# 35 own weight blocks projected between the thirds of the all-token projections of a hybrid decoder layer

## Chip, cores and metric

One Trainium2 chip; the kernel runs on all 8 cores, each doing its own share of the tokens. The metric is the device time in microseconds of the slowest core.

## What is computed

One layer of a decoder with three branches that read one normalised input, cut to what matters here:

```
h = rmsnorm(x, g_norm)
z = h @ w_in      # -> query latent 384, kv latent 256, rotary key 32, z_a, forget f 1024, qb 1024, i 512, z_b, qc, z_c, gates 3072
o_a = latent attention(q from cq, kv latent, cached pages)
f = lb + (1 - lb) * sigmoid(f_raw)                     # recurrence decays
o_b = rmsnorm(hgrn2_recurrence(silu(qb), 1 - f, log f, i, state))
o_c = cross attention(qc, rmsnorm(mem) @ w_mem_kv)
y = x + (sum_n sigmoid(gate_n) * ((o_n * silu(z_n)) @ w_branch_n)) @ w_out
```

Results are the new tokens, the latents, rotary keys, memory keys and values, and recurrence states.

## The kernel before

Each core owns 128 prompt tokens and 8 new ones (OWN = 136), and needs the keys, values and decays of all tokens up to its own (T = 1032, three spans of 344). Weight blocks are 1024 x 128 (0.5 MB). To keep precision every f32 weight block is split in a rounded high part (ScalarE, a cast to fp32r) and the low rest (a subtraction on VectorE or GpSimd), and a product is high x high + high x low + low x high.

The stages that matter, each an in-order program per engine, with semaphores between them and a barrier at the end of a stage:

- **First stage and value tiles** (0 to 77 us of the profile): tokens and four value blocks are loaded and split; squares are added by GpSimd and VectorE (L429) and summed by TensorE (L517, L521).
- **All-token projections** (called stage B, to 211.7 us). `project(b, first)` (L541) runs 11 blocks in three parts of 24 matmuls (three thirds; two for the rotary key block): latents, rotary key, then the 8 heads of the forget gate. Per head VectorE scales the product (L457), ScalarE takes the sigmoid, VectorE makes decays (L459 to L466), TensorE turns them (`turn`, L551) and forms the head's state (`state`, L558), one or two heads later. GpSimd splits the big blocks (L484), six high and six low buffers deep. At the end come three latent-query blocks in plain f32 (L565), turn and state of the last head, and a copy.
- **Own-token stage** (called stage C, 229.8 to 392.5 us). 56 blocks of weights in a ring of five loads and four split buffers: 48 own blocks (recurrence query, memory query, branch gates, merge gates; L1052 for 8 high matmuls of 272 columns, L1059 for 8 low ones of 136 columns in bf16) and 8 memory blocks (L1071, L1074, L1078, 256 columns). ScalarE casts each (L232); GpSimd takes the low part of even blocks, VectorE of odd ones (L236). Blocks go in groups of two; VectorE sums a group out of PSUM (L920), ScalarE activates it, GpSimd multiplies (L912).
- Order on TensorE in stage C: groups 1 to 6, memory groups 7 to 10 with the memory's and the latents' square sums (L1086, L1092), then one own group with the turned memory values (L1102), then the eight **levels** of the recurrence (`level`, L1130 and L1133), one own group after each; own keys turned (L1144), four own groups with the heads of the recurrence output (`head`, L1149 to L1163) between them, output squares (L1177), four more own groups. A level is 8 or 16 small matmuls; then VectorE multiplies keys and queries by block decays (L1000 to L1002; L996 in level 0), which the next level's matmuls wait for, and copies the product under a mask into the attention matrix (L1009). VectorE takes the next level's update only after that level's matmuls.
- The next stages (latent keys and values, from 392.5; attention over prompt and gathered pages, from 428.7; merge and output) are not touched except for where buffers lie and when query and key weights are loaded.

The order of a level and its group on VectorE before, in the kernel's words: `level products; updates; masked copy; summed(g); low(g)`.

Of the kernel before, what the change touches and what calls it, by code (L numbers as in the profile page):

```python
# [35 lines left out]
T = PRE + OWN  # L36
# [25 lines left out]
LEAD = GROUPS[0][1]  # L62
FIRST = [sum(n for _, n in GROUPS[:i]) for i in range(len(GROUPS) + 1)]

# [16 lines left out]
def build(nc, x_t, mem_t, x_own, w_all, w_own, w_mem, w_uq, w_uk, w_ukt, w_uv, w_branch, w_out, vectors,  # L81
# [3 lines left out]
    with ctx:  # L85
# [60 lines left out]
        branchGate = keep.take(12, OWN)  # L146
        mergeBlocks = keep.take(3 * DC, OWN)
        mergeGate = mergeBlocks.rearrange("p (d n) t -> p d n t", n=3)
        qcT = keep.take(HC, OWN)
        cqT = keep.take(QC, OWN)  # L150
        oT = keep.take(12, OWN)
        mkT = keep.take(HC, M)
        mvN = keep.take(2, BW)
        after_keep = keep.at

        rec = Arena(after_keep, WORDS)
        hOwn = rec.take(DC, OWN)
        hBf = sb[:, after_keep:after_keep + DC * OWN // 2].bitcast(BF16).rearrange("p (c t) -> p c t", c=DC)
# [14 lines left out]

        RAW, SPLIT = 3, 6
        work = Arena(early, after_keep)
        raw = [rounded(f"raw_weights{i}", work.at + DC * 128 * i, DC, 128, F32) for i in range(RAW)]
        work.at += RAW * DC * 128
        sig = [work.take(T) for _ in range(2)]
        runs = [work.take(PRE + 1) for _ in range(2)]
        kNat = [work.take(PT, 128) for _ in range(2)]  # L180
        lbt = work.take(6, HB)
        square = sig
        squareSum = Arena(work.at - 6 * HB - 2 * PRE, after_keep).take(T)
        rstd = kpeT
        rstdN = work.take(PT + 2)
        assert x_at + DC * T <= after_rec
        xT = [rounded(f"tokens{c}", x_at + c * T, 1, T, F32)[:, 0, :] for c in range(DC)]
        at = after_rec
        hHigh = [rounded(f"h_high{c}", at + c * T, 1, T)[:, 0, :] for c in range(DC)]
        hLow = [rounded(f"h_low{c}", at + (DC + c) * T, 1, T)[:, 0, :] for c in range(DC)]  # L190
        at += 2 * DC * T
        wHighAll = rounded("weights_high", at, SPLIT * DC, 128)
        wLowAll = rounded("weights_low", at + SPLIT * DC * 128, SPLIT * DC, 128)
        after_split = at + 2 * SPLIT * DC * 128
        wHigh = [wHighAll[:, DC * i:DC * i + DC, :] for i in range(SPLIT)]
        wLow = [wLowAll[:, DC * i:DC * i + DC, :] for i in range(SPLIT)]
        assert after_split <= WORDS - DC * 128

        RING = 5
        RING_AFTER = [None] + [ALL_BLOCKS - SPLIT + i // 2 for i in range(RING - 1)]  # L200
        high_at, low_at = after_split - 2 * SPLIT * DC * 128, after_split - SPLIT * DC * 128
        ring_at = [WORDS - DC * 128]
        ring_at += [(high_at, low_at)[(i - 1) % 2] + DC * 128 * (RING_AFTER[i] % SPLIT) for i in range(1, RING)]
        ring = [Arena(x, x + DC * 128).take(DC, 128) for x in ring_at]

        PARTS = 4
        hParts = rounded("own_h_parts", after_rec, DC, 2 * OWN)
        at = after_rec + DC * 2 * OWN
        ownHigh = [rounded(f"own_weights_high{i}", at + DC * 128 * i, DC, 128) for i in range(PARTS)]
        after_parts = at + PARTS * DC * 128  # L210
        low_parts_at = high_at + DC * 128 * (SPLIT - 1)
        ownLow = [rounded(f"own_weights_low{i}", low_parts_at + DC * 64 * i, DC, 128, BF16) for i in range(PARTS)]
        MEMORY_GROUPS = [g for g, (kind, _) in enumerate(GROUPS) if kind in ("memory key", "memory value")]
        BEFORE_MEMORY, MEMORY_BLOCKS = FIRST[MEMORY_GROUPS[0]] - LEAD, 2 * HC
        AFTER_MEMORY = MEMORY_GROUPS[-1] + 1

        def by_pool(k):

            return k % 2 == 0
# [6 lines left out]

        def own_high(act, k):

            act.wait_ge(s_w[k % RING], 16 * (k // RING + 1))
            if k >= PARTS:  # L230
                act.wait_ge(s_used, k - PARTS + 1)
            nc.scalar.copy(ownHigh[k % PARTS], ring[k % RING]).then_inc(s_ohi, 1)  # L232

        def own_low(eng, engine, k):
            eng.wait_ge(s_ohi, k + 1)
            engine.tensor_tensor(ownLow[k % PARTS], ring[k % RING], ownHigh[k % PARTS].bitcast(F32), ALU.subtract)\  # L236
                .then_inc(s_olp if by_pool(k) else s_olv, 1)
        VALUE_BANK = (3, 4, 5, 6, 7)
# [4 lines left out]
        B_LAT, B_KR, B_F = 4, 4 + KVC, 5 + KVC  # L243

        def wait_slot(eng, b):

            if B_LAT <= b - SPLIT:
                eng.wait_ge(s_bp, b - SPLIT - B_LAT + 1)
            elif b >= SPLIT:
                eng.wait_ge(s_vp, PT + 2)  # L250
# [11 lines left out]
        s_hl = sem("h_low_ready")  # L262
        s_wl = sem("value_weights_split")
        s_bw = [sem(f"weights_loaded{i}") for i in range(RAW)]
        s_bh = sem("weights_rounded")
# [1866 lines left out]
```

## Time and profile before

| | us |
|---|---|
| time, median of 3 runs (lowest, highest) | 573.27 (571.08, 573.96) |
| span of the profiled execution (slowest core, core 1) | 572.4 |
| spans of the eight cores | 552.8 to 572.4 |
| TensorE busy | 504.7 (88%) |
| VectorE, ScalarE, GpSimd busy | 313.1, 209.0, 177.0 |

The profiled execution has no time of its own beside its span. Busy shares are means over stages with different limits, so what a moved block costs is read stage by stage: from windows of the span, and from the timeline of single instructions in them.

### The profile page before, as it was taken

The page shows a single profiled execution, that of the slowest core. Times are in us where ns is not written, and L with a number is a line of the kernel's source. Part 1 is how long each engine was busy: PE and PEld are TensorE (multiplying, and loading weights), DVE is VectorE, ACT ScalarE, POOL GpSimd, SP SyncE. Part 2 cuts the span into 40 slices and gives each one's busy share as a digit, 9 for nine tenths or more (in the row PEclk, how much of TensorE's full clock was granted, in tenths as well). Part 3 has the DMA queues.
Part 4 walks back from the last instruction along what each step waited for, and adds up shares of the span by engine and source line. Part 5 has one row for each costly group of instructions (what it writes and reads, how often), then busy time and mean ns, then how long its engine had stood idle before and what let it go on. Part 6 is the DMA issues. An engine that isn't in the chain of part 4 may idle for free. (4 is left out here: it accounts for less than half of the span.)

```text
span 572.4 us, 8598 instructions; the slowest of 8 cores (552.8 to 572.4 us)
## 1 busy us (share of the span) xinstructions
PE 504.7 (88%) x3633; PEld 448.7 (78%) x3633; DVE 313.1 (55%) x373; ACT 209.0 (37%) x311; POOL 177.0 (31%) x107
## 2 busy tenths in 40 slices
PE   4879999999999997869988899998997299999965
PEld 2658899999999997758878798898973267768964
DVE  3895100455344345699999967388705165332733
ACT  4843030211111114476662435375434042321442
POOL 0660042322000003583678734252007300000830
PEclk9987999999999998988997979998999599999978
DMA  8840023202210000797565545466308900900601
GB/s 208 281 138 6 1 74 110 75 11 100 74 74 0 1 1 0 227 261 234 172 220 170 200 143 194 143 219 163 115 0 248 333 9 1 330 2 13 248 0 41
DMA packets 23768, 69.32 MB, mean 121 GB/s; under 512 B 3153, under 2 KB 5489, under 8 KB 23601
## 3 DMA queue, kind: packets, MB, share of 16 engines
q1 hardware_dynamic: 22034, 63.53, 34.7%
q0 software_dynamic: 1408, 4.72, 2.6%
q8 instruction: 29, 0.48, 0.4%
q10 hardware_dynamic: 288, 0.52, 0.2%
q14 instruction: 9, 0.07, 0.0%
HBM read 65.42 MB, written 2.29 MB: 118 GB/s over the span
## 5 line engine op out<-in xcount | busy, mean ns | idle before, releaser
L236 POOL TENSOR_TENSOR own_weights_low<-sb,own_weights_high 128x1024 bf16<-128x1024 f32 x28 | 70.4, 2514 | 63.2 <-ACT own_weights_high L232 55.1
L232 ACT CAST own_weights_high<-sb 128x1024 fp32r<-128x1024 f32 x56 | 57.3, 1045 | 45.3 <-PE ps L1059 36.2
L1052 PE MATMUL ps<-own_h_parts,own_weights_high 128*128 128x272 f32 x384 | 64.1, 312 | 6.2 <-DVE sb L920 4.0
L1052 PEld LDWEIGHTS ps<-own_h_parts,own_weights_high 128*128 128x128 f32 x384 | 54.4, 202 | 7.8 <-DVE sb L920 4.7
L236 DVE TENSOR_TENSOR own_weights_low<-sb,own_weights_high 128x1024 bf16<-128x1024 f32 x28 | 51.0, 1825 | 15.7 <-ACT own_weights_high L232 8.5
L541 PE MATMUL ps<-h_high,weights_high 128*128 128x344 f32 x264 | 44.0, 322 | 0.6 <-DVE sb L457 0.6
L541 PE MATMUL ps<-h_low,weights_high 128*128 128x344 f32 x264 | 43.5, 320 | 0.0
L541 PEld LDWEIGHTS ps<-h_high,weights_high 128*128 128x128 f32 x264 | 41.7, 188 | 0.9 <-DVE sb L457 0.8
L541 PEld LDWEIGHTS ps<-h_low,weights_high 128*128 128x128 f32 x264 | 42.0, 188 | 0.0
L379 ACT ACTIVATE sb<-sb 128x1032 f32<-128x1032 f32 x8 | 8.5, 1066 | 88.4 <-DVE sb L457 88.4
L484 POOL TENSOR_TENSOR weights_low<-raw_weights,weights_high 128x1024 fp32r<-128x1024 f32 x10 | 28.2, 2834 | 37.7 <-ACT weights_high L326 37.7
L541 PE MATMUL ps<-h_high,weights_low 128*128 128x344 f32 x240 | 39.6, 321 | 0.0
L541 PEld LDWEIGHTS ps<-h_high,weights_low 128*128 128x128 f32 x240 | 38.2, 188 | 0.0
L457 DVE TENSOR_TENSOR sb<-ps,sb 128x1032 f32<-128x1032 f32 x8 | 9.9, 1233 | 48.7 <-PE ps L541 48.7
L1059 PE MATMUL ps<-sb,own_weights_low 128*128 128x136 bf16 x384 | 32.7, 231 | 2.1 <-POOL own_weights_low L236 1.5
L1956 POOL TENSOR_TENSOR sb<-sb 128x136 f32<-128x136 f32 x8 | 4.7, 585 | 80.1 <-DVE sb L1974 80.1
L1059 PEld LDWEIGHTS ps<-sb,own_weights_low 128*128 128x128 bf16 x384 | 23.9, 102 | 6.1 <-POOL own_weights_low L236 2.1
L486 POOL TENSOR_TENSOR own_h_parts<-sb,own_h_parts 128x1088 fp32r<-128x1088 f32 x1 | 3.3, 3282 | 78.0 <-ACT own_h_parts L386 78.0
L494 PE MATMUL ps<-weights_high,h_high 128*128 128x512 f32 x72 | 21.0, 428 | 6.6 <-ACT weights_high L339 6.6
L920 DVE TENSOR_REDUCE sb<-ps 128x272 f32<-128x544 f32 x23 | 16.5, 715 | 16.5 <-PE ps L1059 16.4
L443 DVE TENSOR_TENSOR sb<-ps,sb 128x1032 f32<-128x1032 f32 x2 | 2.5, 1234 | 40.2 <-PE ps L541 40.2
L1420 PE MATMUL ps<-sb 128*128 128x136 f32 x192 | 23.5, 282 | 0.3 <-PEq L1696 0.3
(317 smaller groups left out, 1028.3 us busy)
## 6 DMA issues: line engine op xcount, KB each, us to landing
sb<-w_own SPq DMA_DIRECT2D x48, 512.0 KB, 4.6
raw_weights<-w_all SPq DMA_DIRECT2D x14, 512.0 KB, 4.0
sb<-w_branch SPq DMA_DIRECT2D x24, 256.0 KB, 5.5
sb<-w_mem SPq DMA_DIRECT2D x8, 512.0 KB, 6.7
sb<-w_out SPq DMA_DIRECT2D x8, 512.0 KB, 7.0
tokens<-x_t SPq DMA_DIRECT2D x7, 516.0 KB, 11.3
raw_weights<-w_own SPq DMA_DIRECT2D x3, 512.0 KB, 3.6
sb<-w_uq SPq DMA_DIRECT2D x3, 512.0 KB, 6.7
```

The lines of the kernel that those rows point to most:

```text
L232: nc.scalar.copy(ownHigh[k % PARTS], ring[k % RING]).then_inc(s_ohi, 1)
L236: engine.tensor_tensor(ownLow[k % PARTS], ring[k % RING], ownHigh[k % PARTS].bitcast(F32), ALU.subtract)\
L379: nc.scalar.activation(sig[h % 2], sig[h % 2], ACT.Sigmoid).then_inc(s_sg, 1)
L457: nc.vector.tensor_tensor(spans_of(f), three(0 if h else 3), spans_of(rstd), ALU.mult).then_inc(s_be, 1)
L484: nc.gpsimd.tensor_tensor(wLow[b % SPLIT], raw[b % RAW], high, ALU.subtract).then_inc(s_bl, 1)
L494: return nc.tensor.matmul(bank(VALUE_BANK[i % 5]), x[c][:, t0:t0 + 128], flat(w[:, 4 * c:4 * c + 4, :]), start=start, stop=stop)
L541: mm = nc.tensor.matmul(bank(first + s, n=SPAN), w[:, c, :], x[c][:, SPAN * s:SPAN * s + SPAN], start=part == 0 and c == 0, stop=part == l ...
L920: nc.vector.tensor_reduce(group_out(g), group_parts(g), AX.X, ALU.add).then_inc(s_gs, 1)
L1052: nc.tensor.matmul(out, ownHigh[k % PARTS][:, c, :], hParts[:, c, :], start=c == 0, stop=False, skip_group_check=True)
L1059: mm = nc.tensor.matmul(out[:, 0:OWN], ownLow[k % PARTS][:, c, :], hBf[:, c, :], start=False, stop=c == DC - 1, skip_group_check=True)
L1420: mm = nc.tensor.matmul(branch_view(d)[:, n, :], wb[BRANCHES * d + n][:, k, :], oT[:, 4 * n + k, :], start=k == 0, stop=k == 3, skip_group ...
L1956: nc.gpsimd.tensor_tensor(yT[:, d, :], term[d % 2][:, 0, :], term[d % 2][:, 1, :], ALU.add).then_inc(s_ya, 1)
```

## The change

- `GROUPS` is reordered: latent query (now split in high and low like the others), recurrence query, memory query, branch gates and four merge groups come first. They are `EARLY` = 35 blocks; 59 blocks in all, of which 8 are memory.
- Between the parts of the all-token projections (`STEPS`, 32 of them) TensorE runs 29 own blocks, at most one after each part; five more stand before the last head's turn and one before its state. All early groups share one pair of PSUM banks.
- VectorE makes every low part (`by_pool` is False). Split buffers of own blocks are three deep; the big blocks have a single high and a single low buffer and two raw ones.
- In the own-token stage: two own groups, levels 0 and 1 at once, then memory blocks one by one between the levels, then the other own groups. The latents' and the query's square sums come before level 0; their roots (ScalarE) are waited for by it.

```
-GROUPS = [("latent query", 3)] + [("recurrence query", 2)] * 4 + [("memory query", 2)] * 2
-GROUPS += [("memory key", 2)] * 2 + [("memory value", 2)] * 2
-GROUPS += [("branch gate", 2)] * 6 + [("merge gate", 2)] * 12
+GROUPS = [("latent query", 2), ("latent query", 1)] + [("recurrence query", 2)] * 4 + [("memory query", 2)] * 2
+GROUPS += [("branch gate", 2)] * 6 + [("merge gate", 2)] * 4
+EARLY_GROUPS = len(GROUPS)
+GROUPS += [("merge gate", 2)] * 2 + [("memory key", 2)] * 2 + [("memory value", 2)] * 2 + [("merge gate", 2)] * 6
...
-            return k % 2 == 0
+            return False
...
+        def own_block(pe, k):
+            g = max(g for g in range(len(GROUPS)) if FIRST[g] <= k)
+            if k == FIRST[g] and g:
+                pe.wait_ge(s_gs, g if g <= EARLY_GROUPS else g - 1)
+            out = bank(group_bank(g) + k - FIRST[g], n=2 * OWN)
+            pe.wait_ge(s_ohi, k + 1)
+            for c in range(DC):
+                nc.tensor.matmul(out, ownHigh[k % IN_USE][:, c, :], hParts[:, c, :], start=c == 0, stop=False,
+                                 skip_group_check=True)
+            wait_low(pe, k)
...
+        STEPS = [(b, p) for b in range(B_LAT, ALL_BLOCKS) for p in range(2 if b == B_KR else 3)]
+        LAST_FILL = (5, 1)
+        SPREAD = EARLY - sum(LAST_FILL)
+
+        def own_after(i):
+
+            return range(SPREAD * i // len(STEPS), SPREAD * (i + 1) // len(STEPS))
...
```

VectorE in the projections, after:

```
+                for i, (b, p) in enumerate(STEPS):
+                    h = b - B_F
+                    if p == 2 and h >= 0:
+                        keep_floor(h)
+                    elif p == 2:
+                        keep_latent(b)
+                    elif p == 1 and b == B_KR:
+                        keep_rotary()
+                    blocks(own_after(i))
+                    if p == 2 and h >= 0:
+                        decay(h)
+                blocks(BEFORE_TURN)
+                blocks(BEFORE_STATE)
```

SyncE, ScalarE and TensorE at the start of the own-token stage, after (`high_of(g)` casts the blocks three behind those of group g; block 38 is the second of group G0+1, block 39 the first memory block):

```
+                sp.dma_start(memT, mem_t).then_inc(s_mem, 16)
+                sp.dma_start(levels, c_levels).then_inc(s_lev, 16)
+                sp.dma_start(kcos[0:64, :], c_kcos).then_inc(s_kcos, 16)
+                load_own(sp, EARLY + IN_USE)
+                load_own(sp, EARLY + IN_USE + 1)
...
+                high_of(G0)
+                activate_group(act, G0)
+                act.wait_ge(s_mem, 16)
+                for c in range(DC):
+                    nc.scalar.activation(memHigh[:, c, :], memT[:, c, :], ACT.Copy, scale=vec[:, V_MEM + c:V_MEM + c + 1]).then_inc(s_mh, 1)
+                    if c == 3:
+                        act.wait_ge(s_sum2, 1)
+                        nc.scalar.activation(rstdQ, bank(3, n=OWN), ACT.Sqrt, scale=1.0 / QL, bias=epsilon).then_inc(s_root2, 1)
+                        act.wait_ge(s_sum2, 2)
+                        nc.scalar.activation(spans_of(rstdKv), three(0), ACT.Sqrt, scale=1.0 / KVL, bias=epsilon).then_inc(s_root2, 1)
...
+                group(G0)
+                feature_sums()
+                group(G0 + 1)
+                level(0)
+                level(1)
+                memory_block(BEFORE_MEMORY)
+                level(2)
+                memory_block(BEFORE_MEMORY + 1)
+                level(3)
+                memory_sums()
```

VectorE in the own-token stage, after, from its first own group to level 4:

```
+                group(G0)
+                for c in range(DC):
+                    dve.wait_ge(s_mh, c + 1)
+                    nc.vector.scalar_tensor_tensor(memLow[c], memT[:, c, :], vec[:, V_MEM + c:V_MEM + c + 1], memHigh[:, c, :].bitcast(F32),
+                                                   ALU.mult, ALU.subtract).then_inc(s_ml, 1)
+                nc.vector.tensor_copy(flat(memBf), flat(memHigh).bitcast(F32)).then_inc(s_mb, 1)
+                dve.wait_ge(s_lev, 16)
+                dve.wait_ge(s_zero, 4)
+                group(G0 + 1)
+                level(0)
+                dve.wait_ge(s_root2, 2)
+                latent_scale(0)
+                level(1)
+                latent_scale(1)
+                dve.wait_ge(s_sqm, 1)
...
+                low(BEFORE_MEMORY)
+                level(2)
+                low(BEFORE_MEMORY + 1)
+                latent_scale(2)
+                level(3)
+                dve.wait_ge(s_rootm, 1)
+                chain.link(nc.vector.reciprocal(rstdM, rstdM))
+                memory_kept(MEMORY_GROUPS[0])
+                low(BEFORE_MEMORY + 2)
+                level(4)
```

## Rows read from the trace of the kernel before

**Rows 1.** The cores: span and mean granted clock of TensorE.
```profile
core 1: 572.4 us, clock 0.942
core 2: 561.4 us, clock 0.954
```

**Rows 2.** Waits of all engines, core 1, from 440 to 458 us.
```profile
DVE sb L1551 <- remote: 15.1, 1, 15.1
```

**Rows 3.** Windows of core 1: length, busy per engine (instructions), granted clock, DMA share, GB/s.
```profile
77.15:211.70 134.55, 133.99 (x883) 133.69 (x882) 49.25 (x47) 23.00 (x24) 23.73 (x9) 1.00 0.17 56
...
229.80:262.00 32.20, 24.93 (x210) 22.87 (x211) 26.73 (x21) 17.47 (x27) 20.09 (x10) 0.89 0.85 254
```

**Rows 4.** Timeline at the end of the own-token stage: start, duration, engine, line.
```profile
392.53 1.70 PE L1343 MATMUL ps<-sb 128*128 128x136 f32 x11 [1.97 <-PEq L770]
```

**Rows 5.** Timeline, two own blocks in a row (8 high matmuls each).
```profile
377.72 1.25 PE L1052 MATMUL ps<-own_h_parts,own_weights_high 128*128 128x272 f32 x8
...
379.26 1.25 PE L1052 MATMUL ps<-own_h_parts,own_weights_high 128*128 128x272 f32 x8
```

**Rows 6.** Timeline, two thirds of an all-token block.
```profile
88.76 3.96 PE L541 MATMUL ps<-h_high,weights_high 128*128 128x344 f32 x24
...
92.55 3.96 PE L541 MATMUL ps<-h_low,weights_high 128*128 128x344 f32 x24
```

**Rows 7.** Timeline, the last head's turn, behind its decay.
```profile
222.88 1.64 PE L551 MATMUL ps<-sb 128*128 128x128 f32 x7 [3.47 <-DVE sb L466]
```

**Rows 8.** Timeline, decays of a head beside GpSimd's split.
```profile
122.75 4.09 POOL L484 TENSOR_TENSOR weights_low<-raw_weights,weights_high 128x1024 fp32r<-128x1024 f32 x1 [11.24 <-ACT weights_high L326]
...
124.68 2.25 DVE L462 COPY sb<-sb 128x136 f32<-128x136 f32 x1
```

**Rows 9.** One split alone (timeline), then groups by line in stage C: count, busy, mean ns, idle before.
```profile
237.14 1.21 DVE L236 TENSOR_TENSOR own_weights_low<-sb,own_weights_high 128x1024 bf16<-128x1024 f32 x1
...
L232 ACT CAST own_weights_high<-sb 128x1024 fp32r<-128x1024 f32 x52 | 53.3, 1045 | 45.3 <-PE ps L1059 36.2 <-DMA sb<-w_own 7.8 <-PE ps L1078 1.2
...
L236 DVE TENSOR_TENSOR own_weights_low<-sb,own_weights_high 128x1024 bf16<-128x1024 f32 x28 | 51.0, 1825 | 15.7 <-ACT own_weights_high L232 8.5 <-PEq L288 7.0
...
L920 DVE TENSOR_REDUCE sb<-ps 128x272 f32<-128x544 f32 x23 | 16.5, 715 | 16.5 <-PE ps L1059 16.4
```

**Rows 10.** One line's instructions: duration ns min/median/max, first and last start.
```profile
L429 DVE TENSOR_TENSOR sb<-sb x2: 1233/2325/3417, 37.3 to 40.9; 128x1032 f32<-128x1032 f32 x2
```

**Rows 11.** Timeline, two memory blocks in a row (their first 8 matmuls).
```profile
271.39 1.20 PE L1071 MATMUL ps<-memory_high,own_weights_high 128*128 128x256 f32 x8
...
274.19 1.20 PE L1071 MATMUL ps<-memory_high,own_weights_high 128*128 128x256 f32 x8
```

**Rows 12.** Timeline, matmuls at either clock: levels, and an own block after a wait.
```profile
254.38 2.18 PE L1052 MATMUL ps<-own_h_parts,own_weights_high 128*128 128x272 f32 x8 [2.92 <-DVE sb L920]
...
302.60 3.68 PE L1133 MATMUL ps<-sb 128*128 128x64 f32 x16
...
310.86 2.00 PE L1133 MATMUL ps<-sb 128*128 128x64 f32 x16
```

**Rows 13.** Timeline, the first head of the recurrence output.
```profile
354.14 0.38 PE L1163 MATMUL ps<-sb 128*64 128x128 f32 x2
```

**Rows 14.** DMA issues from 229 to 262 us: count, KB each, us to landing.
```profile
sb<-mem_t SPq DMA_DIRECT2D x1, 1024.0 KB, 9.4
```

**Rows 15.** Groups by line, own-token stage: single operations.
```profile
L929 DVE SCALAR_TENSOR_TENSOR memory_low<-sb,memory_high 128x256 fp32r<-128x256 f32 x8 | 9.2, 1190 | 0.0
...
L942 DVE RECIPROCAL sb<-sb 128x344 f32<-128x344 f32 x3 | 6.9, 2292 | 0.0
```

**Rows 16.** Timeline, VectorE's work of a level.
```profile
313.56 1.28 DVE L1000 TENSOR_TENSOR sb<-sb 128x544 f32<-128x544 f32 x1
...
315.89 1.30 DVE L1009 COPY_PREDICATED sb<-sb,ps 128x512 f32<-128x512 int32 x1
...
339.73 0.68 DVE L1000 TENSOR_TENSOR sb<-sb 128x512 f32<-128x512 f32 x1
```

More of the change, by code:

```diff
@@ L171, in build @@
         s_ident = sem("identity_loaded")
[L174 to L183, printed above, removed]
@@ L184, in build @@
-        rstd = kpeT
-        rstdN = work.take(PT + 2)
+        B_LAT, B_KR, B_F = 4, 4 + KVC, 5 + KVC
+        W = DC * 128
         assert x_at + DC * T <= after_rec
         xT = [rounded(f"tokens{c}", x_at + c * T, 1, T, F32)[:, 0, :] for c in range(DC)]
[L188 to L192, printed above, removed]
@@ L202, in build @@
[L202 to L211, printed above, removed]
@@ new lines, in build @@
+        assert early + 8 * W <= early_at
+        work = Arena(early_at, after_keep)
+        lbt = work.take(6, HB)
+        rstdN = work.take(PT + 2)
+        work = Arena(own_at, late_at)
+        square = [work.take(T) for _ in range(2)]
+        squareSum = work.take(T)
+        vRaw = [rounded(f"value_weights{i}", work.at + W * i, DC, 128, F32) for i in range(4)]
+        assert work.at + 4 * W <= late_at
+        rstd = kpeT
+        work = Arena(merge_at + 2 * (EARLY_GROUPS - GROUPS.index(("merge gate", 2))) * OWN, early_at)
@@ L213, in build @@
+        sig = [work.take(T) for _ in range(2)]
+        runs = work.take(PRE + 1)
+        kNat = [work.take(PT, 128) for _ in range(2)]
         MEMORY_GROUPS = [g for g, (kind, _) in enumerate(GROUPS) if kind in ("memory key", "memory value")]
-        BEFORE_MEMORY, MEMORY_BLOCKS = FIRST[MEMORY_GROUPS[0]] - LEAD, 2 * HC
+        BEFORE_MEMORY, MEMORY_BLOCKS = FIRST[MEMORY_GROUPS[0]], 2 * HC
         AFTER_MEMORY = MEMORY_GROUPS[-1] + 1
+        SILU = [g for g, (kind, _) in enumerate(GROUPS) if kind in ("recurrence query", "branch gate")]
@@ new lines, in group_out, with blocks_of, summed @@
+        def group_out(g):
+            kind, n = GROUPS[g]
+            at = sum(m for other, m in GROUPS[:g] if other == kind)
+            return {"latent query": cqT, "recurrence query": qw, "memory query": qcT, "branch gate": branchGate,
+                    "merge gate": mergeBlocks}[kind][:, at:at + n]
+        def blocks_of(g):
+            return range(FIRST[g], FIRST[g + 1])
+        def summed(dve, g):
+            dve.wait_ge(s_used, blocks_of(g)[-1] + 1)
+            nc.vector.tensor_reduce(group_out(g), group_parts(g), AX.X, ALU.add).then_inc(s_gs, 1)
@@ new lines, in activate_group @@
+        def activate_group(act, g):
+            kind = GROUPS[g][0]
+            act.wait_ge(s_gs, g + 1)
+            x = group_out(g)
+            if kind == "memory query":
+                nc.scalar.activation(x, x, ACT.Copy, scale=SCALE_C).then_inc(s_ga, 1)
+            elif kind == "merge gate":
+                nc.scalar.activation(x, x, ACT.Sigmoid).then_inc(s_ga, 1)
+            else:
+                n = SILU.index(g)
+                if n >= 2:
+                    act.wait_ge(s_gp, n - 1)
+                nc.scalar.activation(sigmoids[n % 2], x, ACT.Sigmoid).then_inc(s_ga, 1)
@@ L281, in build @@
         s_hph = sem("own_h_high")
+        s_hpl = sem("own_h_low")
+        s_hb = sem("own_h_in_bf16")
+        stage_b_sems = [s for s in sems if s is not s_out and s is not s_yst]
         s_ohi = sem("own_weights_rounded")
@@ L624, in build @@
         squareQ = work.take(QC, OWN)
+        blockOnes = work.take(128)
+        memory_at = after_h - 6 * W
+        assert work.at <= memory_at
+        memT = Arena(memory_at, after_h).take(DC, M)
+        memHigh = rounded("memory_high", memory_at + 2 * W, DC, M)
+        memLow = [rounded(f"memory_low{c}", memory_at + 4 * W + c * M, 1, M)[:, 0, :] for c in range(DC)]
+        squaresM = flat(memT)
         reused = Arena(reused_at, reused_at + 3 * T)
@@ L865, in _ @@
                     nc.scalar.copy(mvN[:, j, :], bank(2 + j)).then_inc(s_me, 1)
[L866 to L870 removed]
+                activate_group(act, TAIL)
                 act.wait_ge(s_tk, 2)
@@ L1090, in latent_sums, with feature_sums @@
+                def feature_sums():
+                    pe.wait_ge(s_sqq, 1)
+                    for c in range(QC):
+                        mm = nc.tensor.matmul(bank(3, n=OWN), ones, squareQ[:, c, :], start=c == 0, stop=c == QC - 1,
+                                              skip_group_check=True)
+                    mm.then_inc(s_sum2, 1)
                     pe.wait_ge(s_ks, 1)
```

806 lines of the change are left out of this document (383 added, 423 removed).

## The prediction

> **What bounds the kernel now.** I read the cores first: the time is that of the slowest, core 1, whose span is 572.4 us, where core 2 needs 561.4 [rows 1] and the fastest 552.8. That gap opens late: in the attention stage core 1 waits 15.1 us for gathered cache rows [rows 2]. The change leaves that stage alone, so I carry it over. The profiled span lies 0.9 us under the median of the runs, 573.27; the sum below is a difference, put on the median.
>
> Then the windows [rows 3]. From 77.15 to 211.70 us (projections of all tokens, "stage B") TensorE is busy 133.99 of 134.55 us at a granted clock of 1.00, VectorE only 49. A short tail to 229.80 follows. Then comes the own-token stage ("stage C"), until the next stage's first matmul at 392.5 [rows 4]: 162.7 us, with a clock of 0.89 in its first window and VectorE busy 26.7 of 32.2. TensorE is the bound in B; in C it is the longest engine, with holes.
>
> **Moving the blocks.** One own block costs TensorE 1.54 us when its operands are there: the start of its 8 high matmuls to the start of the next block's [rows 5]. A third of an all-token block takes 3.79 us, start to start [rows 6]. 35 blocks leave C and the tail (32 from C, three latent-query blocks from the tail), 28 of them ahead of the end of the last all-token block, 7 in the tail.
>
> Does the cover hold in B? A head now lasts three thirds, 11.4, plus state and turning, 2.5, plus three own blocks, 4.6: 18.5 us. VectorE's share per head: 1.23 to scale (what an operation of that size takes alone, [rows 10]), decays (scale, scan, two copies, difference) 4.3 to 6.4 with the port contended [rows 8], three splits at 1.21 alone [rows 9], one and a half sums at 0.72 [rows 9], together 10.2 to 13. ScalarE has some 7 (three casts at 1.05 [rows 9], one for the big block, sigmoid, copy). Weights are 0.5 MB per 5 us. The tightest place is the group sum behind the decays: the decays end about 9 us after the head's projection, the own block that may need the sum starts at about 13. The big block's single high buffer is refilled (1.05) while the last third, 3.79, runs, its low one during the next two. So I take no wait. The end of the last all-token block moves by 28 x 1.54 = +43.1 us. Bounds: 0 per block besides its matmuls, or 0.2 per block (a handover not hidden), +5.6.
>
> **The tail.** Before: 18.1 us from 211.7 to 229.8, of which 3.5 is the wait for the last decay [rows 7]. After, counted from the end of the last block: own block 1.5, state and turn to 4.0, ScalarE's copy, behind a cast, to 5.1, state to 6.9, two own blocks to 9.9. VectorE's last decay ends at 9.1, so its split and sum let the third go only at 11.5; two run to 14.6; the next sum lets the fifth start at 16.1; turn to 18.5, last block 20.1, state 21.7, copy 22.5, next stage 22.8. That is +4.7. Stage B and tail: +47.8.
>
> **The first stage.** GpSimd now splits one big block there, not two. The second lay over VectorE's first square addition: one took 3.42, the other 1.23 us [rows 10]. The sums of squares are waited for, so this gives 2.2; a cast now ahead of the value evictions takes 0.2 back. -2.0, bounds -2.2 and 0.
>
> **Stage C after.** Content of TensorE: 16 own blocks 24.6; 8 memory blocks at 2.80 [rows 11] 22.4; levels 2.5 for the first four and 2.0 for the others [rows 12], 17.6; 8 heads at 1.5 (352.81 to 354.3) [rows 13], 12; sums and turns 7.3: 84 us. It will not run so densely. In three pieces from the stage's start:
>
> First, to the start of level 1. Two weight blocks are asked for behind 1.8 MB (memory tokens, masks, rotation table). Data flowed at 254 GB/s in this window [rows 3], the memory tokens took 9.4 us to land [rows 14], so I put these blocks at 10.5 and 12.1. ScalarE casts the second until 13.2, then VectorE, alone and in order: its split 1.2, 8 memory low parts at 0.87 to 1.19 [rows 15], a wait of 0.7 (ScalarE has a table load and two roots between the fourth and the fifth), the cast of memory 1.2, sum 0.7, two splits 2.4, the level's product 1.2, its masked copy 1.4. That is 29.2. TensorE, with 11.7 us of work ahead of level 1, stands still.
>
> Second, to VectorE's update behind level 4. Before, a level's update of 544 and 272 columns ran 1.21, 0.64 and 0.35 us apart and its masked copy of 512 columns 1.30; the late levels' products and copies take 0.68 each [rows 16]. So levels 1 to 3 cost 3.1+1.4, 2.3+1.4, 2.2+0.8 and level 4's update 1.5. A reciprocal of 344 columns took 2.29 [rows 15], so one of 256 takes 1.7 and one of 136 some 0.95. With three of the first and one of the second, the memory squares 2.4, three splits, and a kept group 0.7 the queue holds 28.1. To this the wait for level 1, 1.9 (after such a hole 16 matmuls took 3.68, not 2.00 [rows 12]), and GpSimd's two products over the latents' 1032 columns, which hold the port against VectorE as its split did in [rows 8], 1.8. It ends at 61.0.
>
> Third, TensorE leads: level 5, memory block, 0.6 wait, level 6, block, level 7, two blocks, own block: 80.3; values turned, own block, 2.3 wait (ScalarE's copies stand behind the cast of a block that waits for this own block), keys turned, two own blocks, four heads, two blocks, four heads, two blocks: 108.1. Wait for the output's squares 2.4, sums 1.2, root 0.8; then VectorE's four reciprocals of 136 columns with a split and a sum between, two products: 120.9; next stage at 121.5.
>
> 162.7 - 121.5 = -41.2. Ends: 84 plus the wait before level 1, 17.5, and the 4.7 near the end, 106, if all else hides; 129, if the DMA comes as late as it did once in the old stage (these tokens alone, 1 MB, took those 9.4 us) and GpSimd's products cost their length.
>
> A rule is weighed here. After a wait of 2.92 us the next 8 matmuls took 2.18 us, not 1.25 [rows 12]. The Trainium skill, TensorE: Matmul & The Clock Gate (What's actually happening), has TensorE at 1.2 GHz after idling and at 2.4 once busy. By the rows I charge levels 1 and 3 with 1.7 us each. Were each of the six holes charged so, the sum would be some 7 us higher.
>
> **Sum:** -2.0 + 47.8 - 41.2 = +4.6 us: 577.9, say 578.
>
> **The rivals.** *The levels hide (faster).* Place: the start of C. If weights 38 and 39 land by 6 us and VectorE's memory parts do not stand before level 0, the front loses 8 us, the middle 3: C is 110, the time 567. It decides from C under 117. For it: VectorE's splits no longer meet GpSimd's (1.21 against a mean of 1.83 [rows 9]). Against: VectorE's queue order is fixed and its terms are rows. *Stage B's cover fails (slower by more).* VectorE meets GpSimd's split (4.09 when they overlap, [rows 8]) and products; decays end 3 us later, the sum is late and TensorE waits about 1 us per head, and thereafter pays 0.2 per block: +8 + 5: 590. *The last stage's wait goes.* Cores reach the gathers in another order; core 1's 15 us and core 3's are gone, core 2 (561.4, [rows 1]) leads: 561.4 + 4.6 + 0.9 = 567. *No change of order matters:* C gives what B takes, 573.
>
> **Numbers.** Forecast (C 117.5 to 127, 574 to 583) 0.50; levels hide 0.17; cover fails 0.13; last wait goes 0.10; even 0.10. 0.5% is 2.9 us (570.4 to 576.1), about what a measurement can tell. Faster: 0.17 + 0.10 less a little = 0.25. Same: 0.10 + the lower fourth of the forecast = 0.23. Slower 0.52. The range 567 to 587 leaves out most of "cover fails" and the far end of "levels hide".
>
> **What would show it.** Right: thirds of 3.79 us and own blocks of 1.54 between them, no TensorE wait in the eight heads; last all-token block's end near 253; C's start near 275.5; in C a TensorE hole of 5 us or more before level 0 and another before level 1, VectorE busy almost without a break from 14 to 60 us of C, C about 121 long. Wrong: TensorE waits for VectorE's sum or split in the heads; level 1 before 22 us of C; gathered rows waited for on no core.

## The result and the profile after

The changed kernel takes 580.92 us (median of 20 runs), the kernel before 572.46 us beside it (median of 20). The ratio is 1.0112, 95% interval 1.0085 to 1.0139: 6.4 us slower. Executions in which one half of the chip runs at a lower clock are left out of every ratio here, which is why it is less than the two medians give.

The cores first: the time is that of core 3 now, whose span is 576.0 us; core 1, the slowest before [rows 1], stands beside it.

```profile
core 1: 575.4 us, clock 0.941
core 3: 576.0 us, clock 0.931
```

Then the windows of core 3 (columns as in [rows 3]): stage B, the tail, the first two stretches of stage C, its last 41 us.

```profile
75.10:252.00 176.90, 176.57 (x1329) 174.64 (x1328) 89.05 (x90) 57.90 (x65) 36.62 (x20) 1.00 0.36 105
252.00:275.00 23.00, 17.76 (x170) 16.62 (x168) 16.37 (x17) 12.12 (x15) 0.00 (x0) 1.00 0.37 115
275.30:305.00 29.70, 17.75 (x132) 16.04 (x133) 16.88 (x24) 17.95 (x24) 3.02 (x2) 0.67 0.78 236
305.00:335.00 30.00, 27.57 (x226) 25.99 (x226) 27.80 (x34) 6.99 (x7) 5.87 (x2) 0.87 0.18 55
355.00:396.00 41.00, 38.97 (x268) 33.80 (x266) 15.91 (x20) 14.44 (x18) 0.00 (x0) 0.77 0.34 114
```

Stage B is as dense as it was [rows 3]: TensorE waits 0.3 us in all in 177. Its inside, from the timeline (start, duration, engine, line): two thirds with an own block between.

```profile
242.87 4.02 PE L702 MATMUL ps<-h_low,weights_high 128*128 128x344 f32 x24
246.73 1.17 PE L324 MATMUL ps<-own_h_parts,own_weights_high 128*128 128x272 f32 x8
247.74 0.65 PE L328 MATMUL ps<-sb,own_weights_low 128*128 128x136 bf16 x8
248.19 4.02 PE L702 MATMUL ps<-h_high,weights_low 128*128 128x344 f32 x24
```

246.73 - 242.87 is 3.86 us for the third (3.79 before, [rows 6]), 248.19 - 246.73 is 1.46 for the own block (1.54, [rows 5]).

TensorE's longer waits in the tail and in stage C, but for those at the barriers between stages, stand in brackets at the end of a line:

```profile
257.03 1.78 PE L721 MATMUL ps<-sb 128*128 128x64 f32 x14 [1.00 <-ACT sb L490]
...
263.44 1.27 PE L324 MATMUL ps<-own_h_parts,own_weights_high 128*128 128x272 f32 x8 [1.54 <-DVE sb L297]
...
268.28 1.26 PE L324 MATMUL ps<-own_h_parts,own_weights_high 128*128 128x272 f32 x8 [1.55 <-DVE sb L297]
...
288.20 1.67 PE L324 MATMUL ps<-own_h_parts,own_weights_high 128*128 128x272 f32 x8 [4.11 <-ACT own_weights_high L267]
294.05 0.55 PE L1184 MATMUL ps<-sb 128*8 128x8 f32 x16 [3.25 <-ACT sb L949]
302.84 0.55 PE L1184 MATMUL ps<-sb 128*8 128x8 f32 x16 [4.53 <-DVE sb L1039]
...
353.94 0.45 PE L1214 MATMUL ps<-sb 128*128 128x128 f32 x1 [2.25 <-ACT sb L968]
...
387.57 1.96 PE L1250 MATMUL ps<-sb 128*128 128x272 f32 x4 [2.03 <-ACT sb L978]
...
400.06 2.38 PE L1417 MATMUL ps<-sb 128*128 128x136 f32 x15 [3.58 <-PEq L901]
```

Up to here it is the predicted picture. The last heads and what follows are not. The seventh head's last line, the eighth head and the own block behind it:

```profile
377.33 0.38 PE L1233 MATMUL ps<-sb 128*64 128x128 f32 x2
377.64 0.69 PE L1219 MATMUL ps<-sb 128*128 128x64 f32 x2
378.26 0.69 PE L1221 MATMUL ps<-sb 8*128 8x64 f32 x2
378.88 0.38 PE L1227 MATMUL ps<-sb 8*64 8x8 f32 x2
379.18 0.38 PE L1229 MATMUL ps<-sb 128*64 128x8 f32 x2
379.42 0.67 PE L1231 MATMUL ps<-sb 128*64 128x128 f32 x2
379.88 0.63 PE L1233 MATMUL ps<-sb 128*64 128x128 f32 x2
380.44 2.18 PE L324 MATMUL ps<-own_h_parts,own_weights_high 128*128 128x272 f32 x8
```

The eighth head takes 2.8 us, from 377.64 to 380.44, and an own block's high matmuls 2.18 as after a long wait [rows 12], yet nobody waited: between 357 and 385 there is no hole. TensorE fell to 1.2 GHz while it was busy (granted clock 0.77 in the window); in the first row of four heads the fall came in the third, at 363.86. Before, the heads stood one at a time between the high and the low part of own blocks, and the window with the heads had 1.00 on the same core:

```profile
350.00:392.00 42.00, 40.80 (x380) 36.58 (x377) 24.39 (x24) 21.45 (x28) 16.98 (x7) 1.00 0.70 186
```

At the end, the wait for gathered rows [rows 2] on core 1:

```profile
DVE sb L1601 <- remote: 8.3, 1, 8.3
```

To compare kernels by stage I take marks in each profile and their mean over the eight cores, in us. A mark is the start of an instruction: the first third's first matmul, ScalarE's last copy of the state, the first matmul of level 0, the last of level 7, the first of the next stage; "heads" goes from the first matmul of the first head to the last of the eighth:

| | first third | state copied | level 0 | level 7 | heads, first to last | next stage |
|---|---|---|---|---|---|---|
| before | 77.0 | 228.3 | 292.1 | 342.6 | 17.5 | 392.2 |
| after | 74.4 | 273.2 | 292.9 | 342.0 | 19.6 | 399.3 |

First stage -2.6; stage B and tail from 151.3 to 198.8, +47.5; stage C from 163.9 to 126.1, -37.8; together the next stage starts 7.1 us later. Of that the end shows 6.4.

### The profile page after: what moved, and what is told of

Same layout as the page of the kernel before. It is cut to its first block and busy times, and to the rows that moved or that the text cites. A ratio compares the mean times of both kernels' runs of the same rounds, so it can differ in the third digit from the quotient of the medians.

```text
span 576.0 us, 8628 instructions; the slowest of 8 cores (562.0 to 576.0 us)
## 1 busy us (share of the span) xinstructions
PE 509.1 (88%) x3633; PEld 451.6 (78%) x3633; DVE 310.1 (54%) x406; ACT 216.2 (38%) x315; POOL 100.2 (17%) x78
## 5 line engine op out<-in xcount | busy, mean ns | idle before, releaser
L271 DVE TENSOR_TENSOR own_weights_low<-sb,own_weights_high 128x1024 bf16<-128x1024 f32 x59 | 73.0, 1247 | 80.8 <-ACT own_weights_high L267 80.7
L324 PEld LDWEIGHTS ps<-own_h_parts,own_weights_high 128*128 128x128 f32 x408 | 59.5, 203 | 11.2 <-ACT own_weights_high L267 4.3
L297 DVE TENSOR_REDUCE sb<-ps 128x272 f32<-128x544 f32 (+1 forms) x25 | 17.8, 711 | 36.6 <-PE ps L328 36.6
L315 POOL TENSOR_TENSOR sb<-sb 128x272 f32<-128x272 f32 x10 | 13.9, 1386 | 76.2 <-ACT sb L311 76.2
L652 PE MATMUL ps<-value_weights_high,h_high 128*128 128x512 f32 x72 | 21.0, 428 | 5.6 <-ACT value_weights_high L450 5.6
L652 PE MATMUL ps<-value_weights_high,h_low 128*128 128x512 f32 x72 | 20.7, 423 | 5.0 <-DVE h_low L536 5.0
L536 DVE SCALAR_TENSOR_TENSOR h_low<-tokens,sb,h_high 128x1032 fp32r<-128x1032 f32 x8 | 19.3, 2421 | 8.0 <-ACT h_high L457 4.5
L1493 PEld LDWEIGHTS ps<-sb 128*128 128x128 f32 x192 | 22.6, 190 | 1.1 <-issue 1.0
L652 PEld LDWEIGHTS ps<-value_weights_high,h_low 128*128 128x128 f32 x72 | 14.1, 201 | 10.6 <-DVE h_low L536 7.5
L652 PEld LDWEIGHTS ps<-value_weights_high,h_high 128*128 128x128 f32 x72 | 14.4, 203 | 9.6 <-ACT value_weights_high L450 5.6
```

Source lines behind the costliest of these rows:

```text
L271: engine.tensor_tensor(ownLow[k % IN_USE], ring[RING_PLACES[k]], ownHigh[k % IN_USE].bitcast(F32), ALU.subtract)\
L297: nc.vector.tensor_reduce(group_out(g), group_parts(g), AX.X, ALU.add).then_inc(s_gs, 1)
L315: nc.gpsimd.tensor_tensor(group_out(g), group_out(g), sigmoids[SILU.index(g) % 2], ALU.mult).then_inc(s_gp, 1)
L324: nc.tensor.matmul(out, ownHigh[k % IN_USE][:, c, :], hParts[:, c, :], start=c == 0, stop=False, skip_group_check=True)
L536: nc.vector.scalar_tensor_tensor(hLow[c], xT[c], gain(c), hHigh[c].bitcast(F32), ALU.mult, ALU.subtract)\
L652: return nc.tensor.matmul(bank(VALUE_BANK[i % 5]), x[c][:, t0:t0 + 128], flat(w[:, 4 * c:4 * c + 4, :]), start=start, stop=stop)
```

## The experiments

All edit the changed kernel, but for the sixth and the twelfth, which edit the kernel before. Where no ratio is given, the marks decide alone.

**1. Heads spread, and one group moved ahead of the squares.**

```diff
+    for n, k in enumerate([*blocks_of(TAIL + 2), *blocks_of(TAIL + 3)]):
+        own_block(pe, k, lambda x: head(2 * n + x))
+    group(TAIL + 4)
     pe.wait_ge(s_sqo, 1)
```

> The changed kernel, with the eight heads put one by one between the high and low parts of own blocks again (in groups TAIL+2 and TAIL+3, TAIL+4 ahead of the output squares) instead of four in a row twice. Theory A (TensorE falls to half clock in a run of four heads, though it never waits there, and this is most of the 8.5 us by which the third piece of the stage was longer than predicted): granted clock near 1 from the first head to the end of the stage instead of 0.77, no head over 1.8 us, no own block over 1.4 us behind them, and the next stage starts 3 to 6 us earlier, so 573 to 576 us. Rival B (the end of the stage is VectorE's, and it has work until then whatever TensorE does): the clock may rise, but the next stage starts within 1 us of before, near 579 us. Rival C (the half clock comes from the two waits of 2.3 and 2.0 us in that piece, not from the heads): clock stays under 0.85.

(`own_block` calls its last argument behind the high part and again behind the low one. VectorE takes group TAIL+3 ahead of two sums of the state, to match.)

Ratio to the kernel before 0.9952 (0.9915 to 0.9989). Next stage at 392.8 (after: 399.3). The same window as above, core 3:

```profile
355.00:393.00 38.00, 31.54 (x277) 27.78 (x278) 21.68 (x26) 17.34 (x22) 0.00 (x0) 0.99 0.52 158
```

The clock is back on all eight cores and the stage 6.5 us shorter. But the squares' sums now start 3.3 us behind the last head instead of 7.6, so clock and order are both in this number. Run 5 parts them.

**2. Loads earlier.** The memory's load and those of own blocks 38 and 39 stand between the last loads of the all-token stage:

```diff
+    if n == 2:
+        sp.wait_ge(s_bl, ALL_BLOCKS - B_LAT)
+        load_own(sp, EARLY + IN_USE)
+    if n == 3:
+        load_own(sp, EARLY + IN_USE + 1)
+        sp.wait_ge(s_bp, ALL_BLOCKS - B_LAT)
+        sp.dma_start(memT, mem_t).then_inc(s_mem, 16)
```

> The changed kernel, with the loads of the memory and of own blocks 38 and 39 issued while the last six own blocks of the all-token stage run, not at the start of the next stage behind the levels and the rotation. Theory A (the front of the stage is late because ScalarE stands 9.6 us in front of block 38 with the memory's high parts and both roots queued behind it): TensorE's wait of 4.1 us before block 38 and of 3.3 us before level 0 go, level 1 starts 19 to 22 us into the stage instead of 27.8, the stage is 5 to 8 us shorter, 571 to 574 us. Rival B (VectorE's own queue sets the pace of the levels): level 1 starts after 25 us and the time stays within 2 us, 577 to 580.

Level 0 starts 12.2 us behind the copy of the state, not 19.7, and from that copy to the next stage it is 118.1 us, not 126.1: ScalarE's wait for block 38 was what held the front. But the copy itself is 5 us later (278.2), since the weights of a tail block now came behind 1.5 MB; ScalarE's cast of it waited 5.6 us, and TensorE, core 1:

```profile
276.58 3.23 PE L731 MATMUL ps<-sb 128*128 128x64 f32 x14 [4.35 <-ACT sb L500]
```

Next stage 396.3: the early loads work, but in this place they cost the tail most of the gain.

**3. Other banks in the tail.**

```diff
     def group_bank(g):
+        if g == EARLY_GROUPS - 2:
+            return 0
```

(TensorE's waits follow: this group waits until VectorE has read the last forget head out of those banks, and it and the two groups behind it no longer wait for the sum of the group just ahead.)

> The changed kernel, with the products of the last but one group of own blocks of the all-token stage in banks 0 and 1 instead of 6 and 7, so that TensorE need not wait for VectorE's sum of the group ahead of it. Theory A (the two waits of 1.5 us in the tail are for the bank): both go, the tail is 20 instead of 23 us, 576 us. Rival B (VectorE's splits of these blocks are late as well, queued behind the last decay): the waits move to the low part of the same blocks, the tail shortens by under 1 us, 578 to 579.

Ratio 1.0147 (1.0102 to 1.0191), no gain to be seen. Both waits for VectorE's sum (L297) are gone on core 1, where the last state then waits for ScalarE's copy of the turned decays instead:

```profile
264.49 0.93 PE L718 MATMUL ps<-sb 128*128 128x128 f32 x7
...
268.81 1.77 PE L725 MATMUL ps<-sb 128*128 128x64 f32 x14 [1.89 <-ACT sb L494]
```

ScalarE's copy began at 267.85, behind the cast of a weight block that had landed at 266.90. From the first third to the state's copy it is 197.4 us on that core, and 198.5 as the mean against 198.8. Neither theory named this wait.

**4. GpSimd splits four memory blocks again.**

```diff
     def by_pool(k):
-        return False
+        return k > BEFORE_MEMORY and k % 2 == 0 and k < BEFORE_MEMORY + MEMORY_BLOCKS
```

> The changed kernel, with four of the eight memory blocks (40, 42, 44, 46) split by GpSimd instead of VectorE, one part of the change undone where VectorE is busiest. Theory A (VectorE was 27.6 of 30 us busy between the start of level 1 and level 4; its splits there are a real cost of the change, but TensorE waits for it only some 3 to 4 us in that stretch, and GpSimd's split takes twice as long): the update behind level 4 ends 2 to 4 us earlier, and the time falls by 1 to 3 us, 576 to 578. Rival B (VectorE's splits are what made the kernel slower): 5 us gained, 574 or less. Rival C (GpSimd's split is too slow and slows VectorE's beside it): same or up to 3 us slower, 579 to 582.

Ratio 1.0239 (1.0196 to 1.0283), some 7 us slower than the changed kernel; level 7 is 4.8 us later and the next stage 7.0. Rival C, and more than it asked. In the levels VectorE's small operations wait for GpSimd's long ones (timeline, core 3):

```profile
337.34 0.69 DVE L1033 TENSOR_TENSOR sb<-sb 128x512 f32<-128x512 f32 x1
337.94 0.19 DVE L1034 TENSOR_TENSOR sb<-sb 128x32 f32<-128x32 f32 x1
...
339.20 2.38 POOL L271 TENSOR_TENSOR own_weights_low<-sb,own_weights_high 128x1024 bf16<-128x1024 f32 x1 [7.40 <-ACT own_weights_high L267]
...
340.22 1.91 DVE L1032 TENSOR_TENSOR sb<-sb 128x512 f32<-128x512 f32 x1 [1.45 <-PE ps L1189]
...
341.54 5.58 POOL L997 TENSOR_TENSOR sb<-sb 128x1032 f32<-128x1032 f32 x2
...
342.05 2.85 DVE L1033 TENSOR_TENSOR sb<-sb 128x512 f32<-128x512 f32 x1
344.83 2.32 DVE L1034 TENSOR_TENSOR sb<-sb 128x16 f32<-128x16 f32 x1
347.07 0.71 DVE L1041 COPY_PREDICATED sb<-sb,ps 128x512 f32<-128x512 int32 x1
```

16 columns take 2.32 us beside GpSimd, where 32 took 0.19 alone. The copy at the end came when GpSimd was done. Part of this is not the splits themselves: GpSimd's two products of 1032 columns stand behind them in its queue and came at 341.54, where the changed kernel has them at 322.20. So giving these four splits to VectorE is a gain of the change, not its cost; the other splits were not tried. The Trainium skill, GPSIMD Engine Reference (its table of properties), has GpSimd's way to the on-chip memory shared with VectorE, with contention for VectorE's instructions that have two inputs there; this trace agrees, with the 2.32 us.

**5 and 11. Heads broken up, nothing else.** Groups and the other engines' queues stand as in the changed kernel.

```diff
+    head(0); head(1)
+    places = [[2], [3, 4], [5], [6, 7]]
+    for n, k in enumerate(blocks_of(TAIL + 2)):
+        own_block(pe, k, lambda x: [head(h) for h in places[2 * n + x]])
     group(TAIL + 3)
```

> The changed kernel, with the heads where they are in the order of the groups (all between group TAIL+1 and group TAIL+3) and no other engine's queue touched, but spread over the two blocks of group TAIL+2 as two, one, two, one, two, so that never more than two stand in a row. This parts the two things that the first run changed together. Theory A (the clock): granted clock from the first head to the end of the stage at 0.9 or more, heads end 17.5 us after the first instead of 19.2 to 19.8, and the next stage starts 4 to 6 us earlier than in the changed kernel (399.3 as the mean of its cores), 573 to 576 us. Rival B (the order of the sums, with VectorE's sum and ScalarE's activation of group TAIL+3 ahead of the squares, gave most of it): the next stage starts 1 to 2.5 us earlier, 576.5 to 578.

> The kernel of the fifth run once more, for its time, which that call did not give against the kernel before (its profile had the next stage start at 392.2 us as the mean of the cores, against 399.3 in the changed kernel). Theory A: with the 7 us of the heads gone, the time is that of the kernel before within 0.5%, a ratio of 0.995 to 1.003 against the changed kernel's 1.0112. Rival B (the ends of the cores are set by the rows they gather, not by this stage): a ratio above 1.006.

In both profiles the heads take 15.7 us on every one of the cores (after: 19.6) and the next stage starts at 392.2 and 392.0, 7.1 and 7.3 us earlier: 3.9 in the heads, 2.1 between the last head and the squares' sums (an own group at full clock), 0.8 behind them. Theory A for the stage. The time of the second: ratio 1.0055 (1.0016 to 1.0093), between what A and B said. That is 3 us better than the changed kernel, not 7; run 1, with the next stage at the same place, had 0.9952. So ratios measured at two times differ here by 1% at equal marks, and I take the size from the marks: 7 us of the stage. What of it reaches the end is less sure.

**6 and 12. The kernel before, with heads four in a row.**

```diff
-    group(TAIL + 1, lambda x: head(x))
-    group(TAIL + 2, lambda x: head(4 + x))
+    for h in range(4): head(h)
+    group(TAIL + 1)
+    for h in range(4, HB): head(h)
+    group(TAIL + 2)
```

> The kernel before, with its eight heads four in a row twice (four ahead of group TAIL+1, four ahead of group TAIL+2), as the change has them, and nothing else. Theory A (a row of heads costs the clock wherever it stands): the third and fourth head of a row take 2.3 us or more instead of 1.6, the granted clock of 350 to 392 falls from 1.00 to 0.75 to 0.85, the stage gets 3 to 6 us longer, 576 to 579 us. Rival B (in the changed kernel the waits of 2.3 and 2.0 us around the heads brought the clock down): no fall here, where no wait stands ahead of the heads, and the time stays within 1 us of the kernel before.

> The kernel of the sixth run once more, for its time. Its profile had the next stage of cores 0 to 5 start 6.4 us later than in the kernel before. Theory A: 4 to 8 us slower than the kernel before, a ratio of 1.007 to 1.014. Rival B (the later start is given back by a shorter wait for the gathered rows, as 4 of the changed kernel's 7 us were in its profile): a ratio under 1.005.

Ratio of the second: 1.0128 (1.0095 to 1.0160). This edit alone costs as much as the whole change. Next stage at 398.2 (before: 392.2). The granted clock of the first profile, core 3, and lines of the third and fourth head of its first row and of the own block behind:

```profile
350.00:392.00 42.00, 41.10 (x321) 36.68 (x320) 20.96 (x18) 18.30 (x23) 16.03 (x7) 0.84 0.46 149
```

```profile
351.75 0.43 PE L1149 MATMUL ps<-sb 128*128 128x64 f32 x2
352.12 0.62 PE L1151 MATMUL ps<-sb 8*128 8x64 f32 x2
...
356.46 0.64 PE L1163 MATMUL ps<-sb 128*64 128x128 f32 x2
357.03 2.17 PE L1052 MATMUL ps<-own_h_parts,own_weights_high 128*128 128x272 f32 x8
```

The fall comes within the third head, as in the first row of the changed kernel, with no wait ahead of it.

**7. Loads, better placed.** Block 38's behind the first load of the tail, the memory's and block 39's behind the last.

> The changed kernel, with the loads moved as in the second run but placed otherwise: block 38's behind the first load of the tail, the memory's and block 39's behind the last one, so that no own block of the tail waits for them. In the second run the front of the next stage got 8 us shorter (level 0 started 12.5 instead of 20.4 us behind the copy of the state) and the tail 6 us longer, as block 37's weights came late. Theory A: the tail is 23 us as in the changed kernel, level 0 starts 12 to 15 us behind the copy of the state, and the next stage starts 5 to 8 us earlier, 571 to 574 us. Rival B (VectorE takes the gain back in the levels): level 0 is early, and the start of the turned keys within 2 us of the changed kernel.

Tail 23 us as in the changed kernel (state copied at 272.8). Level 0 starts 12.3 us behind the copy, level 7's last matmul at 336.0 (342.0), next stage 392.9: 6.4 us earlier, 5.9 of it behind the state's copy, the rest mostly from a first stage that was shorter in this profile. VectorE is then the next to be waited for, core 3:

```profile
283.85 0.55 PE L1187 MATMUL ps<-sb 128*8 128x8 f32 x16 [0.30 <-ACT sb L952]
293.18 0.55 PE L1187 MATMUL ps<-sb 128*8 128x8 f32 x16 [6.80 <-DVE sb L1042]
```

**8. Heads as in run 1 and loads as in run 7.**

> The changed kernel with both edits, the heads spread as in the first run and the loads as in the third of these. Theory A (two separate costs, which add): next stage 12 to 15 us earlier than in the changed kernel, at 385 to 387 us; with last stages as long as in the kernel before, some 8 us under the kernel before, 564 to 568 us. Rival B (the rows gathered from the other cores land at a time that the start of the last stages doesn't set): the wait for them takes back what the start gains, and the time stays at 570 or above.

On cores 0 to 5 the next stage starts at 385.1, 14 us earlier: the two costs add. (Cores 6 and 7 were late before this stage began.) The time gives no ratio here, so B stays open; run 9 answers it.

**9 and 10. Three edits, then a fourth.** Run 9 is run 5's heads, run 7's loads, and the squares ahead of ScalarE's work for group TAIL+3. Run 10 adds:

```diff
     level(0)
-    dve.wait_ge(s_root2, 2)
-    latent_scale(0)
     level(1)
-    latent_scale(1)
 ...
-    latent_scale(2)
     level(3)
 ...
+    for n in range(3): latent_scale(n)
     group(TAIL + 1)
```

> The changed kernel with three edits: the heads broken up as in the fifth run, the output squares ahead of ScalarE's work for group TAIL+3 in its queue (so that they start as the last head ends), and the loads of the memory and of blocks 38 and 39 as in the seventh. Theory A (the costs are separate and add: 7 us of the heads, 6.4 us of the front, 2 us of the squares): the next stage starts at 383 to 386 us against 399.3 in the changed kernel and 392.1 before, and with last stages of up to 180 us the time is 562 to 567. Rival B (the rows from the other cores land at a time of their own): the wait for them grows by as much as the start gains and the time stays above 569.

> The same as the run before it, and VectorE's three reciprocals of the latents' scales (6.9 us), which stand ahead of levels 1, 2 and 3 in its queue, put behind the last level and ahead of group TAIL+1. Theory A (in the levels VectorE is the bound, 27.7 of 30 us busy, and what leaves its queue there comes off the path): level 7 ends 4 to 7 us earlier, the next stage starts 3 to 6 us earlier, 558 to 563 us. Rival B (the levels wait for TensorE's memory blocks as much as for VectorE): level 7 ends under 2 us earlier and the time is the same as in the run before.

Run 9: 566.66 us, ratio 0.9887 (0.9813 to 0.9961), next stage 384.9. Run 10: 559.39 us, ratio **0.9725** (0.9662 to 0.9788), level 7 at 330.4 instead of 335.7, next stage 380.5. VectorE's queue was the pace of the levels: 6.9 us out of it took 5.3 off. It beats the kernel before by 2.75% and, by the two ratios, the changed kernel by 3.8%.

The 5.3 us are not all the reciprocals'. GpSimd's two products, which need them, left the levels as well, and in run 9 (the first two lines, core 3) a split of VectorE's beside them took 2.65 us, in run 10 (the third) 1.22:

```profile
316.34 5.88 POOL L1002 TENSOR_TENSOR sb<-sb 128x1032 f32<-128x1032 f32 x2 [30.35 <-DVE sb L1028]
320.65 2.65 DVE L271 TENSOR_TENSOR own_weights_low<-sb,own_weights_high 128x1024 bf16<-128x1024 f32 x1
316.58 1.22 DVE L271 TENSOR_TENSOR own_weights_low<-sb,own_weights_high 128x1024 bf16<-128x1024 f32 x1
```

And the first reciprocal, ahead of level 1, gave nothing: without it VectorE waits 4.34 us for that level's matmuls, not 2.16.

In run 10 the heads are in the same order on all cores; core 2 keeps the clock, core 3 loses it with the same instructions and no wait:

```profile
346.00:362.00 16.00, 16.00 (x136) 13.55 (x134) 14.88 (x9) 4.28 (x6) 5.70 (x2) 1.00 0.69 220
```

```profile
346.00:373.00 27.00, 27.00 (x146) 22.75 (x146) 17.35 (x11) 5.66 (x8) 5.67 (x2) 0.59 0.44 143
```

Their heads take 15.6 and 24.7 us. On core 3 the fall shows right behind the first two heads, where an own block's 8 high matmuls take 2.00 us, and the clock stays low through the own halves between the other heads. With the heads in this order 3 of 32 cores' profiles fell (core 1 in run 9, cores 3 and 4 in run 10; none in runs 5 and 11), with one head at a time (runs 1 and 8) none of 16.

## Why the prediction was right, and where it missed

It forecast 578.0 us; the ratio on the 573.27 us of the first runs gives 579.7, on the 572.46 us measured beside the change 578.9. The direction, and stage B, the tail and the front of stage C, came by the mechanism that was forecast. That the total is as near as it is owes something to luck: one step failed by 9 us, and misses the other way hid it. The steps, on core 3:

- **First stage**, -2.0: the first third starts 2.1 us earlier on that core (75.1 against 77.2), 2.6 as the mean. Right.
- **Stage B**, +43.1, last all-token block to end near 253: it ends at 252.05. No wait in the heads; own block 1.46 for 1.54 and third 3.86 for 3.79. The low bound of a handover, 0, was the true one.
- **Tail**, 22.8 us: 23.0, with the waits where they were put, 1.00, 1.54 and 1.55. Stage B and tail +47.8, measured +47.5 as the mean of the cores.
- **Stage C, first piece**, level 1 at 29.2 from the stage's start: 27.8. ScalarE's cast of the second late block was to end at 13.2 and ends at 13.1.
- **Second piece**, VectorE's update behind level 4 at 61.0: it ends at 55.4, the piece 27.6 for 31.8. (The first expectation's 8.5 us for the third piece counts from 56.1, where the masked copy behind that update ends; the sum had only the update.) I priced a level's update with a row in which VectorE ran beside GpSimd (1.28 us for 544 columns [rows 16]); it was GpSimd's product for a group, not a split, on core 1 before:

```profile
312.70 1.57 POOL L912 TENSOR_TENSOR sb<-sb 128x272 f32<-128x272 f32 x1
```

  Level 1 has no own group beside it now and GpSimd is idle there; its update's operations stand 0.64 us apart on core 3:

```profile
307.04 0.73 DVE L1030 TENSOR_TENSOR sb<-sb 128x544 f32<-128x544 f32 x1 [2.16 <-PE ps L1187]
307.68 0.72 DVE L1031 TENSOR_TENSOR sb<-sb 128x544 f32<-128x544 f32 x1
308.31 0.72 DVE L1032 TENSOR_TENSOR sb<-sb 128x544 f32<-128x544 f32 x1
```

  The updates of levels 1 to 3 so cost 1.9, 1.6 and 1.4 for 3.1, 2.3 and 2.2: 2.7 of the 4.2.
- **Third piece**, 60.5: 69.6. This is the step that failed. "Four heads, two blocks, four heads" went in at 1.5 us a head, from the kernel before, in which each head stood between big matmuls ([rows 13] has one line of it; the first head goes from 352.93 to 354.45 on core 1); that duration holds at 2.4 GHz. In a row of four the heads brought TensorE to 1.2 GHz, and such a head takes 2.8 us. Undone (runs 5, 11) it is 7 us at the mark; done to the kernel before (run 12) 6 us at the mark and 1.28% of the time. The other 2 us of the miss are not traced.
- **Last stages** carried over: not quite. From the next stage's start to the end core 1 took 179.9 us and core 3 takes 175.9; the wait for gathered rows went from 15.1 to 8.3. That 4.0, the second piece's 4.2 and the first's 1.4 cancel the third piece's 9.1, so the total is better than its parts.

One sum is off: eight levels at 2.5 and 2.0 are 18.0 us, not 17.6, which leaves the content of the stage at 84.

Of the rivals, "the levels hide" came nearest: with early loads the front did shrink (run 7: level 0 came 7.3 us sooner behind the state's copy, the next stage 6.4 us earlier; the rival had 8 for the front and 3 for the middle), but in the changed kernel itself level 1 came at 27.8, past the 22 that was to decide. "Cover fails" had nothing: stage B has 0.3 us of waits in all. Of "What would show it", stage B, the tail, the start of C and VectorE's full queue were met. "C about 121 long" was not (125.0 on core 3), and no hole of TensorE in C's front reached 5 us: there were two ahead of level 0, 4.11 and 3.25, and one of 4.53 ahead of level 1.

The rule that I weighed, of TensorE's two clocks, I applied to waits alone. The Trainium skill, TensorE: Matmul & The Clock Gate (What's actually happening), says that the gate is set "based on how busy the PE has been recently". Here the clock fell, and stayed low, in a window that shows TensorE busy for 27.00 of 27.00 us (run 10, core 3; heads of 8 to 128 columns with halves of own blocks between). So an unbroken timeline does not tell that the clock is up.

Open: why core 1 in run 9 and cores 3 and 4 in run 10 fell where the other cores kept the clock; and why the wait for gathered rows got shorter.

## What to carry to other kernels

When a change regroups small matmuls, cost them with the clock of the new neighbourhood: put them between big ones, one head of 1.6 us at a time here, as pairs of them still fell on 3 of 32 cores, and read the granted clock of the window in the trace, since TensorE shows busy without a break. When work leaves a stage, its front becomes the bound: list which transfers and which in-order queues (here ScalarE's cast in front of block 38, with the memory and two roots behind it) the first waits of the shorter stage end on, before counting the content as the gain. And move off the pacing engine's queue what nobody needs yet: three reciprocals, 6.9 us, and the GpSimd products behind them gave 5.3.

## What the runs showed of the hardware

- TensorE fell from 2.4 to 1.2 GHz in the third or fourth head of a row of four, without a wait, in the changed kernel and in the edited kernel before: an own block's 8 high matmuls behind it took 2.18 us for 1.25. With one head at a time between own blocks it did on none of 16 cores' profiles. With pairs it differed between cores of one execution, and not always on the same ones: 15.6 us or 24.7 for the same instructions.
- A VectorE product of 16 columns took 2.32 us beside GpSimd's products of 1032, where one of 32 took 0.19 alone.
- The stages behind the own-token stage last 160 to 165 us on some cores and 168 to 180 on others, in one kernel and one execution, mostly by halves of the chip; which half is the long one changed between profiles (cores 0 to 3 in run 12, 4 to 7 in runs 1, 9 and 10), and the wait for gathered rows was seen only on the long one.
